# The order of eight experts in a two-layer encoder: the two with 64 slots move from places 7 and 8 to places 3 and 8

### What is the reference?

```python
D_MODEL, SEQ, D_FF, N_EXPERTS, TOP_K = 1024, 256, 2816, 8, 2

def swiglu(t, w_gate, w_up, w_down):
    return (jax.nn.silu(t @ w_gate) * (t @ w_up)) @ w_down

def moe_swiglu(h, w_router, w_gate, w_up, w_down):
    B, S, Dm = h.shape
    t = h.reshape(B * S, Dm)
    logits = (t @ w_router).astype(jnp.float32)
    top_vals, top_idx = lax.top_k(logits, TOP_K)
    top_w = jax.nn.softmax(top_vals, axis=-1)
    gates = jnp.sum(jax.nn.one_hot(top_idx, N_EXPERTS, dtype=jnp.float32) * top_w[..., None], axis=1)
    out = jnp.zeros((B * S, Dm), dtype=jnp.float32)
    for e in range(N_EXPERTS):
        ye = swiglu(t, w_gate[e], w_up[e], w_down[e]).astype(jnp.float32)
        out = out + gates[:, e:e + 1] * ye
    return out.astype(h.dtype).reshape(B, S, Dm)
```

### What was edited?

The place of each rank in the order becomes a list, `RANK_AT`: the expert with the seventh most tokens is computed at place 2, those of ranks 2 to 5 one place later, and the one with the fewest stays at place 7. The number of slots, the rows of the outputs in `y_rows` and the counts of the semaphores for group B follow from that list, and the constants for them are written by 22 small memsets on GpSimd (POOL) in place of an iota and two memsets. `B_CHUNKS` is as before; `y_row(p)` is the first output row of a place.

```diff
-CAPS = [SLOTS] * 6 + [A_SLOTS] * 2 + [SLOTS]
+RANK_AT = [0, 1, 6, 2, 3, 4, 5, 7]
+CAPS = [SLOTS if r < 6 else A_SLOTS for r in RANK_AT] + [SLOTS]
...
-    B_CHUNKS = sum(has_b(p) for p in range(E)) * CHUNKS
+    def b_before(p):
+
+        return sum(has_b(i) for i in range(p))
+
+    def y_row(p):
+        return sum(CAPS[:p])
+
+    B_CHUNKS = b_before(E) * CHUNKS
 
     def b_chunk_of(p, c, step=None):
 
-        return p * CHUNKS + c if step is None else of_step(step, CHUNKS, B_CHUNKS + c)
+        return b_before(p) * CHUNKS + c if step is None else of_step(step, CHUNKS, B_CHUNKS + c)
...
-            pool.memset(caps[:], float(SLOTS)).then_inc(ffn_const_made, 1)
+            for p in range(E):
+                pool.memset(rank_at[:, p:p + 1], float(RANK_AT[p])).then_inc(ffn_const_made, 1)
+            for p in range(E - 1):
+                pool.memset(caps[:, p:p + 1], float(CAPS[p])).then_inc(ffn_const_made, 1)
+                pool.memset(dest0[:, :, p:p + 1], float(y_row(p) + 1)).then_inc(ffn_const_made, 1)
...
-            pool.iota(dest0[:], pattern=[[0, TT], [SLOTS, E - 1]], base=1, channel_multiplier=0,
-                      allow_small_or_imprecise_dtypes=True).then_inc(ffn_const_made, 1)
...
-            pool.memset(caps[:, E - 2:E - 1], float(A_SLOTS)).then_inc(ffn_const_made, 1)
...
-                    pool.dma_start(y_dram[p * SLOTS:p * SLOTS + A_SLOTS, h * 512:(h + 1) * 512],
+                    pool.dma_start(y_dram[y_row(p):y_row(p) + A_SLOTS, h * 512:(h + 1) * 512],
                                    y_sb[h * A_SLOTS:(h + 1) * A_SLOTS, 0:512]).then_inc(y_stored, 16)
                 if has_b(p):
-                    pool.wait_ge(y_b_copied, p + 1)
+                    pool.wait_ge(y_b_copied, b_before(p + 1))
...
                     if has_b(p):
-                        pe.wait_ge(y_b_copied, p if step is None else of_step(step, 1, B_CHUNKS // CHUNKS))
+                        pe.wait_ge(y_b_copied, b_before(p) if step is None else of_step(step, 1, B_CHUNKS // CHUNKS))
...
-                link(dve.tensor_tensor(at_place[:], other(place[:]), own(slot_iota[:, 0:E]), ALU.is_equal))
+                link(dve.tensor_tensor(at_place[:], other(place[:]), own(rank_at[:]), ALU.is_equal))
```

More of the change, by code:

```diff
@@ L410, in build_trunk @@
         caps = sb("caps", [P, E - 1])
+        rank_at = sb("rank_at", [P, E])
         gap = sb("gap", [P, TT, E])
@@ L1017, in _ @@
                       allow_small_or_imprecise_dtypes=True).then_inc(ffn_const_made, 1)
-            pool.iota(dest0[:], pattern=[[0, TT], [SLOTS, E - 1]], base=1, channel_multiplier=0,
-                      allow_small_or_imprecise_dtypes=True).then_inc(ffn_const_made, 1)
-            pool.wait_ge(ffn_const_made, 8)
+            pool.wait_ge(ffn_const_made, 6 + E + 2 * (E - 1))
             pool.affine_select(out=before0[:], in_=before0[:], compare_op=ALU.is_gt, fill=0.0, base=0,
@@ L1047, in store_y @@
                 for h in range(2):
-                    pool.dma_start(y_dram[p * SLOTS:p * SLOTS + A_SLOTS, h * 512:(h + 1) * 512],
+                    pool.dma_start(y_dram[y_row(p):y_row(p) + A_SLOTS, h * 512:(h + 1) * 512],
                                    y_sb[h * A_SLOTS:(h + 1) * A_SLOTS, 0:512]).then_inc(y_stored, 16)
                 if has_b(p):
-                    pool.wait_ge(y_b_copied, p + 1)
+                    pool.wait_ge(y_b_copied, b_before(p + 1))
                     for q in range(4):
-                        pool.dma_start(y_dram[p * SLOTS + A_SLOTS:(p + 1) * SLOTS, q * FC:(q + 1) * FC],
+                        pool.dma_start(y_dram[y_row(p) + A_SLOTS:y_row(p + 1), q * FC:(q + 1) * FC],
                                        y_sb[tile(q), 512:3 * FC]).then_inc(y_stored, 16)
@@ L2544, in routing_constants @@
             def routing_constants():
-                dve.wait_ge(ffn_const_made, 12)
+                dve.wait_ge(ffn_const_made, 9 + E + 2 * (E - 1))
                 link(dve.tensor_copy(before[:], before0[:]))
```

### Where does the old version spend its time?

How to read it: one execution, slowest core, us unless ns; L and a number is a source line. 1 busy time by engine, 2 the same in 40 slices (tenths; PEclk the granted TensorE clock), 3 DMA queues, 4 the chain that set the end, 5 groups by cost and what they waited for, 6 DMA issues and landing times.

```text
span 1065.0 us, 22278 instructions
## 1 busy us (share of the span) xinstructions
PE 1029.5 (97%) x9903; PEld 578.6 (54%) x9903; DVE 270.4 (25%) x418; ACT 250.7 (24%) x426; POOL 54.4 (5%) x140
## 2 busy tenths in 40 slices
PE   8999999999999899999999999999999999999675
PEld 8887888888998654444444444444444444332121
DVE  7676544556587310000000000000000000000012
ACT  6765534435676100000000000000000000100111
POOL 4000000000110000000001001000100100100100
PEclk9999999999999899999999999999999999999998
DMA  8477556543638899999999999999999999999994
GB/s 285 172 259 277 187 191 201 160 155 130 230 108 295 306 341 380 419 405 369 401 417 360 379 419 398 369 404 412 347 397 419 377 377 416 417 407 420 420 418 199
DMA packets 125149, 347.24 MB, mean 326 GB/s; under 512 B 7368, under 2 KB 40176, under 8 KB 125056
## 3 DMA queue, kind: packets, MB, share of 16 engines
q1 hardware_dynamic: 119760, 331.64, 81.9%
q0 software_dynamic: 4560, 13.41, 3.7%
q10 hardware_dynamic: 736, 0.80, 0.2%
HBM read 341.10 MB, written 4.72 MB: 325 GB/s over the span
## 4 chain that ended last, share of the span: by engine, by line
PE 86%; DMA 7%; DVE 3%; SPq 2%; issue 1%; ACT 1%; POOL 0%; DVEq 0%; POOLq 0%; ACTq 0%
PE ps L2001 26%; PE ps L2054 13%; PE ps L2005 10%; PE ps L1533 8%; PE ps L1535 8%; PE ps L1534 8%; PE ps L2059 5%; DMA ring<-in_moe_w_down 4%; SPq L822 2%; DMA ring<-in_moe_w_gate 2%; DMA raw_gu<-in_w_in 1%; PE ps L2016 1%; DMA gains<-tok_rows,tok_row 1%; PE ps L2089 1%; PE ps L1540 0%
## 5 line engine op out<-in xcount | busy, mean ns | idle before, releaser
L2001 PE MATMUL ps<-ring,xg 128*32 128x512 f32 (+1 forms) x3072 | 383.8, 553 | 10.3 <-DMA ring<-in_moe_w_up 6.1
L2054 PE MATMUL ps<-ring,moe_ht 128*32 128x512 f32 x1408 | 178.4, 594 | 6.1 <-DMA ring<-in_moe_w_down 6.0
L2005 PE MATMUL ps<-ring,xg 128*32 128x256 f32 x2048 | 176.6, 380 | 0.0
L2001 PEld LDWEIGHTS ps<-ring,xg 128*32 128x32 f32 x3072 | 110.4, 110 | 111.6 <-issue 46.0
L2005 PEld LDWEIGHTS ps<-ring,xg 128*32 128x32 f32 x2048 | 73.2, 110 | 147.2 <-issue 147.2
L1533 PE MATMUL ps<-hi_gu,xt_hi 128*128 128x512 f32 (+1 forms) x352 | 132.6, 377 | 2.2 <-DVE lo_gu L2193 1.3
L1535 PE MATMUL ps<-hi_gu,xt_lo 128*128 128x512 f32 (+1 forms) x352 | 129.2, 367 | 0.0
L1534 PE MATMUL ps<-lo_gu,xt_hi 128*128 128x512 f32 (+1 forms) x352 | 129.0, 367 | 0.0
L1428 ACT ACTIVATE moe_silu<-ps 128x512 f32<-128x512 f32 (+1 forms) x24 | 13.3, 553 | 351.1 <-PE ps L2005 279.7
L2701 DVE TENSOR_TENSOR moe_hidden<-moe_silu,ps 128x512 f32<-128x512 f32 (+1 forms) x24 | 15.2, 632 | 281.6 <-PE ps L2005 170.8
L2691 DVE COPY moe_ht<-ps 128x256 f32<-128x256 f32 (+1 forms) x18 | 7.1, 395 | 295.0 <-PE ps L2027 295.0
(11 more groups left out here) (326 smaller groups left out, 880.4 us busy)
## 6 DMA issues: line engine op xcount, KB each, us to landing
ring<-in_moe_w_down SPq DMA_DIRECT2D x88, 1024.0 KB, 8.3
ring<-in_moe_w_gate SPq DMA_DIRECT2D x56, 1024.0 KB, 8.4
ring<-in_moe_w_up SPq DMA_DIRECT2D x56, 1024.0 KB, 8.9
ring<-in_moe_w_gate SPq DMA_DIRECT2D x40, 768.0 KB, 6.7
ring<-in_moe_w_up SPq DMA_DIRECT2D x40, 768.0 KB, 6.7
raw_gu<-in_dense_w_gate SPq DMA_DIRECT2D x22, 512.0 KB, 3.9
raw_gu<-in_dense_w_up SPq DMA_DIRECT2D x22, 512.0 KB, 4.9
raw_d<-in_dense_w_down SPq DMA_DIRECT2D x11, 1024.0 KB, 4.8
```

Of the source, the lines that this page charges most:

```text
L2001: last = pe.matmul(ps[tile(q), (B_GATE, B_UP)[part], 0:w // 2], xg[:, rows_at, k, tile(g)], weights[:, h * w // 2:(h + 1) * w // 2], start ...
L2005: last = pe.matmul(ps[tile(q), (B_GATE_B, B_UP_B)[part], 0:FC], xg[:, rows_at, k, A_SLOTS:SLOTS], weights[:, q * FC:(q + 1) * FC], start=k ...
L2054: last = pe.matmul(ps[tile(q), B_YA, :], moe_ht[:, at:at + 32], weights[:, h * 512:(h + 1) * 512], start=start, stop=stop)
```

### How long did it take before?

| | before |
|---|---|
| median of three runs | 1065.04 us (1063.89 to 1066.39) |
| the profiled execution | 1066.72 us, its span 1065.0 us |
| TensorE (PE) busy in the span | 1029.5 us (97%) |
| weight queue (q1) | 331.64 MB in the span |
| mean granted TensorE clock | 0.992 of full speed |

### What happened to the run time?

New time over old: 0.9847, so faster.

| | before | after |
|---|---|---|
| median of four runs | 1064.47 us (1063.30 to 1066.39) | 1048.41 us (1048.10 to 1050.59) |
| ratio, 95% interval | | 0.9847 (0.9834 to 0.9859) |
| the profiled execution | 1066.72 us, span 1065.0 us | 1048.10 us, span 1046.3 us |
| granted TensorE clock, mean | 0.992 | 0.995 |

A forecast was written before the change was run, and what follows sets the result against it. Bounds: TensorE, 90.7 us per 96-slot expert, and weight loads, 82.6 us per expert at 419 GB/s. Down blocks end at 1031 instead of 1052.8, 22 us earlier; 1 us weight waits and 1 us returned rows taken back: 1045 us, 1040 to 1054.

The forecast's parts named there:

- The main cause: Last expert, before: ring drained by the seventh, so it runs at the pace of the loads, 963 to 1052.8, 89.8 us.
- wide experts refill the ring: Four wide experts after the narrow one at place three: ring about full again when the last expert starts.
- the DMA could do more than 390 GB/s in the wide stages: Wide stages: loads reach 419 GB/s when nothing holds them; the queue waits for TensorE to free ring slots.
- The rival: Wide stages: 390 GB/s is all they allow, ring never refills, time about 1066 us; no chance of its own given.
- The work ahead of the last expert: TensorE work before the last expert: the same less 2.6 us, so the last expert still starts near 960.
- the last expert's own need: Last expert at TensorE's pace: 62.4 us, last six down blocks 5.3, closing transposes and additions 3; 70.5 us in all.
- The refill: Wide experts behind the narrow one: about 8 of 16 pieces drained, some 8 us or three pieces spare each; just suffices.
- the waits left over: Waits for weights after the change: 1 us allowed, because the refill just suffices.
- The returned rows: Rows ScalarE waited 12.5 us for: arrive hardly before they are needed; with wide stores ahead, 1 us allowed.

### Why was the prediction right, and the term that it sized wrongly?

The forecast was 1045 us in a range of 1040 to 1054, faster with a chance of 0.94; it became 1048.41 us, from 1064.47.

**The main cause.** Before, the seventh and the eighth expert needed weights faster than the DMA brings them: a narrow expert takes 62.5 us of TensorE, and its 34.6 MB take 83 us at 415 GB/s. The seventh lived on the 16 pieces in the ring, and the eighth was left with the pace of the loads: 89.7 us. With half of its loads left out and nothing else changed, it took 66.5 us and the kernel 1040.67 us in place of 1064.82. So 24.2 us of the kernel before were loads that TensorE waited for. Done the same way to the changed kernel, it went from 1048.41 to 1042.25 us: 6.2 us are left. So about 18 of 24 us of waiting went, where the time fell by 16: the two kernels with halved loads, which should have been alike, differ by 1.6 us (1040.67 and 1042.25). In their traces the difference lies ahead of the experts: from the experts' first matmul to the last down block both take 662.4 us, where the kernel before takes 686.6 and the changed one 669.8. Counted so, 24.2 us of waiting became 7.4; 1.1 of the 16.8 us between lie in the first expert, which has the same place in both (80.7 against 79.6 us), and are not of the order. With the order alone put back, and all the rest of the new code kept, the kernel took 1064.78 us beside 1064.05 of the one before.

**That wide experts refill the ring: right.** A wide expert keeps TensorE busy for 90.7 us and leaves the loads time to spare. With one wide expert between the two narrow ones the kernel took 1059.7 us, with four 1048.4, with five 1045.7; with none, and all the rest of the new code, 1064.8. It is not enough that the two do not touch: each wide expert between them brings its share, until the last expert is nearly at TensorE's pace.

**That the DMA could do more than 390 GB/s in the wide stages: right.** The rival was that the DMA share of 1.01 in the wide stages meant a DMA at its limit, and that the ring would never refill: about 1066 us. The queue's own waits decided against it. It stood 72.4 of 91 us in the wide experts waiting for TensorE to free a slot, and in the trace after, with room in the ring, the DMA engines moved 413 GB/s in the same experts, in place of 389 to 395, while the share went from 1.01 to 1.03 only. The share did not tell a queue that is held from one that is not; the throughput and the queue's waits did. The Trainium skill, "Perfetto Trace Analysis", section "Identifying the Most-Contended Engine", says that with 16 DMA engines occupancy is misleading, and asks for the HBM utilization, which is the total DMA throughput over a peak. The traces agree (389 to 395 against 413 GB/s).

**The work ahead of the last expert, and the last expert's own need: right.** The last expert was said to start near 960 and to need 70.5 us (its terms, 62.4, 5.3 and 3, add up to 70.7); it started at 957.7 and needs 69.3 us, with the loads halved. Of the 2.3 us by which it started earlier, 1.5 lie ahead of the experts, where the traces differ by up to 2.0 us with either order (first expert matmul at 364.1 to 366.1 us). The TensorE work is only shifted: the last expert carries 2.8 us more (66.5 in the old order), since the down blocks of the expert before it are wide ones, and the fourth carries as much less.

**The refill and the waits left over: sized too small, and this is the step that failed.** The prediction gave each wide expert 8 us of spare loading, three pieces, called the refill just sufficient, and allowed 1 us of waits for weights. They came to 6.2 us. (By its own figures, four times three pieces for some eight that were drained, the refill had pieces to spare; the 1 us was not worked out from them.) The weight queue's row (packets, MB, share) of the trace after, first in the narrow expert, 534.79 to 597.51 us, then in the four wide ones behind it, which start at 597.51, 685.53, 776.31 and 867.08 and end at 957.67 us:

```profile
q1 hardware_dynamic: 7055, 25.11, 98.7%
...
q1 hardware_dynamic: 9827, 35.79, 100.0%
...
q1 hardware_dynamic: 9900, 36.08, 99.6%
...
q1 hardware_dynamic: 10047, 36.62, 99.5%
...
q1 hardware_dynamic: 10086, 36.78, 100.0%
```

The narrow expert drained 34.6 - 25.1 = 9.5 MB, where the prediction had 34.6 - 26 = 8.6. The four wide ones brought 145.3 MB for the 138.4 that they used, 6.9 MB of refill: 1.7 MB each, under two pieces and not three. The 2.6 MB that were missing are 6.3 us at 415 GB/s, near the 6.2. Three things had been left out of the 8 us. The stores of the outputs and the gathering of the next tokens, about 0.8 MB an expert, use the same DMA engines. The rate of all traffic was 413 GB/s on average and not 419. And the first of the four took 88.0 us in place of 90.7, since the down blocks that it carries over are narrow, so that its loads had 2.7 us less. Counted in time and not in ring contents, an estimate for one more wide expert, as long as the loads never pause, is 5.4 us (90.7 us less the 85.3 that 35.4 MB take at 415 GB/s), and the kernel with one between gained 5.1. It does not hold once the ring is nearly full: a fifth wide expert brought 2.7 us, and the queue waited 57.9 us for free slots in the one ahead of the last expert.

The time came out only 3.4 us above the forecast because two errors ran the other way: the last expert needed 1.2 us less than was said, and the 1 us allowed for returned rows was not spent. That part of the agreement is luck.

**The returned rows: allowed 1 us, cost nothing.** ScalarE waits 14 to 16 us for them, but with the weights in time TensorE was busy for 69.28 of 69.30 us all the same.

### What carries over to other kernels?

Where stages that are bound by loads and stages that are bound by compute share one buffer of prefetched data, two load-bound stages in a row cost what the buffer cannot hold; between them, put as many compute-bound stages as it takes to refill what one of them drains. Count that in bytes: what the stage takes out less what arrives in its time, against the spare bytes of each stage between, with all the other traffic of the DMA engines taken off; once the buffer is nearly full, one more brings less. The Trainium skill, "Perfetto Trace Analysis", section "Optimization Strategy", says that kernels whose most-contended engine changes over time may gain by interleaving those regimes. The runs agree and give it a size here: 5 us with one stage between, 16 with four, 19 with five.

### What did the runs show of the hardware beside that?

After a wait of 1.95 us for weights in the last expert before, one block of 16 matmuls ran at a granted clock of 0.55 in its stretch, near the lower of the two levels (1.2 of 2.4 GHz), and took 3.42 us in place of 1.92:

```profile
985.00:999.50 14.50, 10.20 (x84) 2.67 (x84) 0.00 (x0) 1.29 (x3) 4.91 (x6) 1.00 1.03 420
999.50:1003.10 3.60, 3.42 (x16) 0.59 (x16) 0.00 (x0) 0.00 (x0) 0.00 (x0) 0.55 1.02 420
1003.10:1010.00 6.90, 3.84 (x32) 0.83 (x32) 0.00 (x0) 1.25 (x2) 0.00 (x0) 0.99 1.02 417
```

The block was 1.5 us longer by it, but this is not shown to be a part of the gain: right behind it TensorE was idle again for 3.06 of 6.90 us, waiting for the next pieces, so a faster block would have waited for them longer. The last expert after, with fewer and shorter waits, stays at 1.00.

The rate of unheld loads was not constant. In the outlying execution with the first narrow expert at the sixth place (1068.2 us) it stood at 351 to 371 GB/s from about 840 to 900 us, where the changed kernel's wide stages have some 413; a mean of 366 over 830 to 900 us:

```profile
DMA packets 7297, 25.60 MB, mean 366 GB/s; under 512 B 522, under 2 KB 522, under 8 KB 7290
```

A milder stretch, 387 GB/s over 725 to 752 us, lies in the trace after as well, in a wide expert whose loads the ring held back little (the second behind the narrow one, which refilled 1.5 MB). No run here shows the cause. The Trainium skill, "HBM Reference", section "Specifications (TRN2)", says that two cores share a memory domain and get about 358 GB/s each when both stream. Whether a neighbour was at work, no run here shows.
